# Interleaving two groups of projection tiles beside a state-space scan, and spreading its three units

### What does this kernel compute?

```python
h = rmsnorm(x, norm_w)
q, k, v, z_a, xbc, z_b, dt_raw, g_a, g_b = split(h @ w_in)
attn = sink_attention(q, k, v, ...)
xs, bm, cm = split(causal_conv(xbc))                       # width-4 convolution, silu
# SSD, per chunk: decay = exp(masked differences of the running sum acs)
w = einsum('bcign,bcjgn->bcijg', cm, bm)[..., None] * decay
y = einsum('bcijgh,bcjghp->bcighp', w, x * dt)             # inside the chunk
y = y + einsum('bcign,bcghpn->bcighp', cm, h_in) * exp(acs)  # from the state
y = (y + d_skip * xs) * silu(z_b)
y = rmsnorm_of_two_groups(y, ssd_norm_w)
o_a = (attn * silu(z_a)) @ w_o_attn
o_b = y @ w_o_ssd
x = x + (sigmoid(g_a) * o_a + sigmoid(g_b) * o_b) @ w_out
```

### What was edited?

The eight gb tiles move from behind the ga/oa pairs to between the za tiles: za0, gb0, za1, gb1, and so on, then ga0, oa0, and so on. The three units of the state part start behind tiles 3, 11 and 19 instead of 3, 9 and 15, and the second half of the first two units comes two tiles behind the first half instead of one. The steps that gate and normalise y move from tiles 22 to 28 to tiles 26 to 30. The gates of branch b are now made while the memory that they lay in (that of acs_b, the running sums) is in use, so they are put in three free places.

```diff
-STREAM += ([("za", f, 0) for f in range(KT)] + [t for f in range(KT) for t in (("ga", f, 0), ("oa", f, 0))]
-           + [("gb", f, 0) for f in range(KT)] + [("ob", f, 0) for f in range(KT)] + [("out", f, 0) for f in range(KT)])
+STREAM += ([t for f in range(KT) for t in (("za", f, 0), ("gb", f, 0))]
+           + [t for f in range(KT) for t in (("ga", f, 0), ("oa", f, 0))] + [("ob", f, 0) for f in range(KT)] + [("out", f, 0) for f in range(KT)])
...
-BESIDE_SSD = STREAM[AT["za", 0, 0]:AT["gb", KT - 1, 0] + 1]
+BESIDE_SSD = STREAM[AT["za", 0, 0]:AT["oa", KT - 1, 0] + 1]
...
+    at_gates = a.take(4 * DENSE)
...
-    acs_b, gate_b = words(at, NH, DENSE, of=hp_f), words(at, KT, DENSE, of=hp_f)
+    acs_b = words(at, NH, DENSE, of=hp_f)
...
+    gate_b = [row_tile[:, i * DENSE:(i + 1) * DENSE] for i in range(3)] + [words(a.take(DENSE), DENSE, of=hp_f)]
+    gate_b += [words(at_gates + i * DENSE, DENSE) for i in range(4)]
...
-    for u, first in enumerate((3, 9, 15)):
-        steps = {"start": 0, "turn": 1, "mix": 2, "first": 4, "second": 5}
+    for u, first in enumerate((3, 11, 19)):
+        steps = {"start": 0, "turn": 1, "mix": 2, "first": 4, "second": 6}
         if u == OT:
             steps = {"start": 0, "turn": 1, "pick": 2, "mix": 3, "first": 5, "second": 6}
...
-    for i, kind in ((22, "gate"), (23, "square"), (24, "mean"), (25, "root"), (27, "scale"), (28, "low")):
+    for i, kind in ((26, "gate"), (26, "square"), (27, "mean"), (28, "root"), (29, "scale"), (30, "low")):
...
-                    gate(t, gate_b[:, t[1], :]).then_inc(S["act_emptied"], 1)
+                    gate(t, gate_b[t[1]]).then_inc(S["act_emptied"], 1)
...
-                dve.scalar_tensor_tensor(gate_b[:, f, :], gate_b[:, f, :], 1.0, bank_of(SEG_AT[t])[:, 0:DENSE], ALU.add, ALU.mult)\
+                dve.scalar_tensor_tensor(gate_b[f], gate_b[f], 1.0, bank_of(SEG_AT[t])[:, 0:DENSE], ALU.add, ALU.mult)\
...
-                dve.tensor_tensor(merged_raw[:, f, :], gate_b[:, f, :], merged_a[:, f, :], ALU.add).then_inc(S["m_sum"], 1)
+                dve.tensor_tensor(merged_raw[:, f, :], gate_b[f], merged_a[:, f, :], ALU.add).then_inc(S["m_sum"], 1)
```

### What did one profiled run look like?

The page is one execution under the profiler, slowest core; times in us unless marked ns, Lnnn a source line. Parts: engine busy times, 40 slices in busy tenths (PEclk is TensorE's granted clock), DMA queues, the critical chain, the costliest instruction groups (busy, mean ns, idle before and its releaser), DMA issues.

```text
span 659.1 us, 13144 instructions; the slowest of 8 cores (647.5 to 659.1 us)
## 1 busy us (share of the span) xinstructions
PE 609.4 (92%) x4508; PEld 583.2 (88%) x4508; DVE 438.7 (67%) x777; ACT 355.0 (54%) x643; POOL 75.4 (11%) x115
## 2 busy tenths in 40 slices
PE   6999988799999998798899999999997989998797
PEld 5898988689999997798799999899996989998797
DVE  3879888406655577669567885866798773555654
ACT  4568768625665463657265654585483543264431
POOL 0120034401031015000020002000021110000000
PEclk8999999899999999989899999999998998899799
DMA  8654561112322245212152134633341333349453
GB/s 223 190 164 139 173 219 65 66 40 98 121 96 96 97 118 172 99 65 96 33 173 85 65 96 120 174 103 105 124 151 65 129 112 113 106 129 268 140 166 125
DMA packets 30944, 81.07 MB, mean 123 GB/s; under 512 B 3232, under 2 KB 13344, under 8 KB 30880
## 3 DMA queue, kind: packets, MB, share of 16 engines
q1 hardware_dynamic: 27248, 67.60, 32.7%
q0 software_dynamic: 3632, 12.64, 6.5%
HBM read 77.23 MB, written 2.73 MB: 121 GB/s over the span
## 4 chain that ended last, share of the span: by engine, by line
PE 61%; DVE 16%; issue 8%; ACT 8%; DMA 6%; DVEq 1%; ACTq 0%; POOL 0%; SPq 0%; POOLq 0%
PE banks L1667 16%; PE banks L1668 15%; PE banks L1669 15%; DMA w_lo_f<-w_tiles 5%; DVE w_lo L1164 3%; DVE shared L1337 3%; PE banks L1856 3%; PE banks L1843 2%; DVE hp_f L1201 2%; ACT w_hi L741 1%; PE banks L1799 1%; PE banks L1800 1%; ACT shared L803 1%; DMA ho_hi_f<-x_t 1%; DVE shared L1252 1%
## 5 line engine op out<-in xcount | busy, mean ns | idle before, releaser
L1667 PE MATMUL banks<-hp,w_hi 128*128 128x258 f32 (+2 forms) x544 | 168.5, 310 | 4.3 <-DVE w_lo L1164 4.3
L1668 PE MATMUL banks<-hp,w_hi 128*128 128x258 f32 (+2 forms) x544 | 164.9, 303 | 0.0
L1337 DVE SCALAR_TENSOR_TENSOR shared<-shared,params_sb 128x385 f32<-128x385 f32 (+3 forms) x126 | 96.0, 762 | 103.4 <-POOL shared L575 53.7
L1669 PE MATMUL banks<-hp,w_lo 128*128 128x258 f32 (+2 forms) x544 | 164.8, 303 | 0.0
L741 ACT ACTIVATE w_hi<-w_lo_f 128x1024 fp32r<-128x1024 f32 x110 | 115.5, 1050 | 83.5 <-DMA w_lo_f<-w_tiles 83.4
L1164 DVE TENSOR_TENSOR w_lo<-w_lo_f,w_hi 128x1024 fp32r<-128x1024 f32 x103 | 126.9, 1233 | 49.7 <-ACT w_hi L741 48.6
L1667 PE MATMUL banks<-ho_hi,w_hi 128*128 128x264 f32 (+3 forms) x432 | 133.1, 308 | 6.1 <-ACT at_hi_f L912 3.5
L1668 PE MATMUL banks<-ho_lo,w_hi 128*128 128x264 f32 (+3 forms) x432 | 128.3, 297 | 0.0
L1669 PE MATMUL banks<-ho_hi,w_lo 128*128 128x264 f32 (+3 forms) x432 | 128.2, 297 | 0.0
L1667 PEld LDWEIGHTS banks<-hp,w_hi 128*128 128x128 f32 x544 | 104.7, 192 | 5.0 <-issue 4.6
L1668 PEld LDWEIGHTS banks<-hp,w_hi 128*128 128x128 f32 x544 | 104.5, 192 | 0.1
(11 more groups left out here) (245 smaller groups left out, 892.6 us busy)
## 6 DMA issues: line engine op xcount, KB each, us to landing
w_lo_f<-w_tiles SPq DMA_DIRECT2D x110, 512.0 KB, 3.6
row_tile<-x_rows POOLq DMA_DIRECT2D x10, 512.0 KB, 3.8
hp_f<-x_t SPq DMA_DIRECT2D x2, 1032.0 KB, 12.6
hp_f<-x_t POOLq DMA_DIRECT2D x2, 1032.0 KB, 9.4
hp_f<-acs_dram POOLq DMA_DIRECT2D x2, 1024.0 KB, 11.1
hp_f<-x_t SPq DMA_DIRECT2D x2, 776.0 KB, 6.1
hp_f<-x_t POOLq DMA_DIRECT2D x2, 776.0 KB, 7.5
shared<-x_t SPq DMA_DIRECT2D x1, 1056.0 KB, 13.2
```

The lines of the kernel that those rows point to most:

```text
L1337: ins = dve.scalar_tensor_tensor(acc[:, i % 3, H0:n], pre[:, slot, j:n - H0 + j], conv_wb[:, c, j:j + 1], acc[:, i % 3, H0:n], ALU.mult, A ...
L1667: pe.matmul(out, w_hi[:, w, k, :], hi[:, k, :], start=k == 0, stop=False)
L1668: pe.matmul(out, w_hi[:, w, k, :], lo[:, k, :], start=False, stop=False)
L1669: mm = pe.matmul(out, w_lo[:, w, k, :], hi[:, k, :], start=False, stop=k == KT - 1)
```

### What were the times without the change?

| | before |
|---|---|
| median of three runs | 664.4 us |
| profiled execution, its time | 661.01 us |
| profiled execution, span of the slowest core | 659.1 us |
| spans of the 8 cores | 647.5 to 659.1 us |
| TensorE busy | 609.4 us (92%) |
| VectorE busy | 438.7 us (67%) |
| ScalarE busy | 355.0 us (54%) |

### What was predicted before the run?

TensorE is 92% busy, with VectorE binding beside the state part at 490 to 510 us; 664.4 less 6 for idle time and clock, plus 2 for the tail, gives 660.4 us, range 655.5 to 665.5.

### What happened to the run time?

Change in run time: +0.95%.

The changed kernel took 671.56 us (median) against 663.64 us of the kernel before; the ratio on record is 1.0095 with a 95% interval of 1.005 to 1.014 (the quotient of the two medians is 1.012). In one of its four executions (704.06 us) the cores of one die ran slower at a lower granted clock, and executions like it are left out of every ratio here. In a second measurement, with six executions, the ratio was 1.008 (1.0039 to 1.012). The forecast was 660.4 us, faster, with a range of 655.5 to 665.5.

The account below looks back on a forecast made before the run.

Parts of the forecast that it names:

- The 4.5 us of idle time should mostly go: At 490 to 510 us, alternating za and gb tiles lowers VectorE's mean demand, removing most of TensorE's 4.5 us idle time.
- And with them the slower clock: At 490 to 510 us, the slower granted clock goes with the idle time: 0.17 of 8.22 us, or 1.4 us.
- and one more for the later units: At the later units of the state part, which have more room, one more us comes off beside the 5 us.
- Some 2 us more: In the tail, y steps squeezed from seven tiles into five make mean matmuls and first ob tile wait 2 us more.
- stay, or hide behind that wait: In the tail, the late weight load of 10.34 us and its 3.4 us wait stay, or hide behind the y wait.
- The way to the other side: At the first ob tile, y's low parts behind a weight part loading 10.34 us: some 7 us wait, about 667 us.
- The rivals: From the follow-up runs: alternating order or gates' new places cost something, or the loss lies ahead of the za tiles.

### Why was the prediction wrong?

**The main cause.** The change set the steps that normalise y too close to the first ob tile, which needs y. TensorE waited 6.1 us there, where it had waited 0.8 us, and ran at a mean granted clock of 0.71 in the 10 us after it, where it had 1.00. With the third unit and these steps moved two tiles earlier, and nothing else, the kernel took 664.27 us beside 670.22 us of the changed kernel on the same chip, and 666.34 us of the kernel before. A second wait, 4.1 us at the first oa tile, counts too: with the second unit one tile later it was 1.6 us, the clock behind it stayed at 1.00, and the ratio to the kernel before was 0.9979 (0.9933 to 1.0025) instead of 1.008 to 1.0095. Either move alone brings back about the whole loss, because the loss is a balance: the change also took waits away (0.8 us of idle time ahead of the first oa matmul, 1.6 us behind the first ob matmul). With both waits gone, in the run that also set the halves of a unit closer, the kernel was 0.4% faster than before. The changed kernel with both moves, and nothing more, was not run, so the shares of the two waits are not shown exactly.

**"The 4.5 us of idle time should mostly go"** (TensorE's at 490 to 510 us before the change). This step failed. TensorE is busy through 490 to 510 us now, but the idle time came back at 536.4 to 540.5 us, 4.1 us long; up to the first oa matmul the idle time only fell from 5.6 to 4.8 us. The forecast read the old hole as too much VectorE work in a run of za tiles, and thinned the mean demand from 2.3 to 1.7 us per tile. The hole was mostly a matter of order: the first half of a unit stands on VectorE directly ahead of the low part that the first oa tile waits for, and the second half waits for the first. The change moved the oa tiles from place 9 to place 17, and the second unit's first half to place 15, so the same two neighbours met again. With the new order and the old places of the units, where the demand was thinned all the same, the three waits that made up the 4.5 us were still 1.0, 1.7 and 0.9 us on the slowest core. That kernel took 0.9969 (0.9929 to 1.0009) of the time before: alternating the tiles showed about 0.3%, within the uncertainty, and not 5 us. The forecast also took the step of 1.94 us for the last of a half; a step that adds to the state (0.69 us) follows it, and the old wait of 1.7 us was for that one.

**"And with them the slower clock", 1.4 us, "and one more for the later units".** Both failed with it: the mean clock from za to ob went from 0.96 to 0.945, and the idle time there from 9.4 to 13.3 us. The sum also gave the clock back once for the old waits and did not charge it for the new one in the tail. The Trainium skill, "TensorE: Matmul & The Clock Gate", section "What's actually happening", says of the clock that "the default state is throttled, and activity releases the throttle". This case's rows agree at the first ob tile: 1.00 behind a wait of 0.8 us, 0.71 behind one of 6.1 us.

**"Some 2 us more" in the tail** (the wait at the first ob tile, which the squeezed y steps would make). This term had the right sign and was mis-sized: 6.1 us, and about 2.9 us of clock (0.29 of 10 us). The forecast counted places, five instead of seven. What counts is a chain of 20.9 us from the mean matmuls to the low parts of y: a gate that waits for the next tile, a table load of 1.28 us, the logarithm and exponential, six small VectorE steps (604.8 to 607.9 us), a weight part, eight scalings, eight high copies (3.25 us), a weight copy, and its weight part. TensorE had mean matmuls and four tiles to lay beside it, 15.3 us. The difference is the wait, within half a microsecond. On the table load the Trainium skill, "ScalarE: Activation LUTs", section "What ACT_TABLE_LOAD costs", has some 1283 ns for the load and 1380 ns for a drain. The load agrees; of a drain nothing is to be seen here, since the gate ahead of the load ends 0.02 us before it and the logarithm starts 0.02 us after it, and the measurement decides.

**The late weight load and its wait "stay, or hide behind that wait".** This step held: the load hides. The load that made TensorE wait 3.4 us took 10.3 us and was issued 0.8 us ahead of the first ob matmul. In the changed kernel it is issued some 6 us ahead of it, because that matmul comes late, and took 5.3 us on the slowest core and up to 11.0 us on another; no core is idle between the first ob and the first out matmul.

**The way to the other side.** The forecast said how it would be wrong if it was, at about 667 us, and that was the right place and nearly the right size: some 7 us at the first ob tile, with the low parts of y behind the weight part of the second ob tile. The cause it gave was wrong. It was not a load slowed by the state's stores; that load had landed at 610.12 us, 5.7 us after its issue; the weight tile's high copy stood behind eight high copies of y in ScalarE's order, and began as soon as they were done (613.39 us).

**The rivals.** That the alternating order or the gates' new places cost something is not borne out: the run that kept both and moved the state part back took 0.9969 (0.9929 to 1.0009) of the time before. That the loss lay ahead of the za tiles is ruled out by the second measurement of the changed kernel, whose median core began them at 461.7 us (466.7 us the first time, 462.3 us in the kernel before) and which was still 0.8% slower.

### What carries over to other kernels?

When steps are moved along an ordered stream, list for each consumer the chain of instructions in front of it, engine by engine in program order, and add up their durations against the work that the consumer's engine has in the meantime; the number of places between them says little. A hole next to a busy engine is not always a matter of load: look at which instruction stands directly ahead of the one that is waited for, and whether the move keeps the two neighbours together. Price a new wait of several microseconds on TensorE with the slower clock behind it: here 2.9 us behind a wait of 6.1 us.

### What did the runs show of the hardware?

The granted clock behind a wait can cost nearly half as much again as the wait. In the 10 us from the matmul that had waited it was 0.71 behind a wait of 6.1 us (2.9 us lost) and 0.85 behind one of 4.1 us (1.5 us lost); it was 1.00 behind waits of 0.8 us at the first ob tile and of 1.6 us at the first oa tile. The last wait alone does not tell: with the new order and the old places of the state part, the first oa matmul waited 0.9 us, 1.5 us behind a wait of 2.1 us, and the clock was 0.68 in the 10 us from it. And the same instructions took the cores of all profiles 457.8 to 473.0 us up to the first za tile, with 14.7 us of this spread inside one execution, so that the slowest cores of two single executions say little about a change of 1%.
